# Hybrid attention layer on 8 cores: three of four embedding-gate blocks moved between key and value blocks, sparse heads at a closer spacing

## The chip, the cores and the metric

The kernel runs on the 8 NeuronCores of one Trainium2 chip. Each core computes 128 of the 1024 rows of the output and does so without talking to the others; all run the same program on differently rotated inputs. The metric is the device time of the slowest core, in microseconds (us), as a median of several runs. Each core has TensorE (PE, matrix products), VectorE (DVE), ScalarE (ACT), GpSimd (POOL) and SyncE (SP, which here only issues transfers). The page writes PEld for TensorE's weight loads.

## The reference

One layer; x is 1024 x 2048, all in float32.

```python
proj = x @ w_in + b_in
qa, ka, va, ga, qb, kb, vb, gb, qi, ki, wi = jnp.split(proj, SPLIT_IDX, axis=-1)
ya = chunk_relpos_attention(qa, ka, va, rel_bias)       # 8 heads, band of 9 chunks of 64 keys
qb, kb, qi, ki = rotary of each
yb = indexed_sparse_attention(qb, kb, vb, qi, ki, wi, topk)   # best 256 of 1024 keys by an indexer, 8 heads, one key/value head
y = jnp.concatenate([ya * jax.nn.silu(ga), yb * jax.nn.silu(gb)], axis=-1) @ w_out
ple = jax.nn.sigmoid(x @ w_pg + b_pg) * (p_i @ w_ple)
return layer_norm(ALPHA * x + y + ple, ln_g, ln_b)
```

(The excerpt leaves out reshapes.) `ple` is what the moved blocks compute: the gate `x @ w_pg` with its sigmoid, and the embedding product `p_i @ w_ple`. It depends on nothing that the attention computes.

## The kernel before

**Blocks and slabs.** The weights stream through each core once, as 172 slabs of 128 x 1024 floats (512 KB), after a first phase of 16 transfers of x and of the first weights. The list `BLOCKS` (L75) gives the order. A key or value block of the band heads (K0 to K7, V0 to V7) has 2 slabs; each slab is used for 48 matmuls against 640 rows of x, in 4 sub-steps (`SUBS`), so a K or V block has 8 steps. The other blocks compute 512 output columns for the core's own 128 rows: QI0, QA0/1, QB0/1 (queries), GA0/1, GB0/1 (gates of the two head groups), PG0 to PG3 (the embedding gate) with 8 slabs each, PLE0 to PLE3 (the embedding product) with 1, OA0 to OA3 and OB0 to OB3 (output projection, first and second half of its rows) with 4. There one slab is one step of 6 matmuls of 512 columns.

**Three products for one.** Every float32 operand is split in a high part that TensorE takes at full rate and a low part. For each slab ScalarE makes the high part (L766), and VectorE (L892) or, for one slab in three (`pool_splits`: n % 3 == 2), GpSimd (L567) subtracts it from the raw slab to get the low part. There are 5 raw buffers (`RAW`) and 4 split ones (`SPLIT`), 7 from GB0 on. SyncE issues slab n's transfer once the low part of slab n - 5 is made. The split of slab n + 3 stands on each engine at step n.

**The order by hand.** `make_schedule` (L132) puts all work in one list, `SCHEDULE`, and every engine walks it from top to bottom and picks its part. Step numbers count from 0; a stage with number n stands behind step n. Each of the 16 heads has the stages scores (PE), least (DVE: adds the bias or mask and takes the minimum, L997), exp (ACT, L854), norm (DVE, L1002 and L1004), two turns (PE transposes L684, ACT copies L772, DVE subtracts L898), pv (PE, L756/L757), pv_sum (DVE, L1008 to L1013). The band heads 0 to 7 hang on the V blocks: scores h at step 1 of V h, least, exp and norm one step apart, the turns at steps 6 and 7, the value copy v_evac (L1121) at step 7, and the turning of the values and pv in the block behind, whichever that is. k_evac (ACT L831, DVE L1107) stands at the end of K h. The sparse heads 8 to 15 start at V7's end + 8 + `B_PERIOD[0]` * i // `B_PERIOD[1]` steps, with the offsets of `B_STAGES` (scores 0, least 1, exp 2, norm 3, pv 10, pv_sum 11, y_hi 13, y_lo 14) and `B_TURNS` (6, 8). The 64 picks that find the best 256 keys (L1067, L1062, 8 keys each pair) stand at three of four steps of the K and V blocks from K2 on.

**A gate block.** PG j needs a bias row, which GpSimd loads at the block's fourth step (L535), once the row before it was used; VectorE adds it to the finished bank (`evac`, L969), ScalarE applies the sigmoid one step later (L809, with a table load of its own when exp came before), and VectorE multiplies with the bank of PLE j and adds to the output row (L1082, L1085) two steps behind PLE j. PG j and PLE j use one bank each of a ring of four; a K or V block takes two.

**Where pv_sum lives.** `pv_sum` is one buffer; for the sparse heads ScalarE (y_hi, L877) and VectorE (y_lo, L1148) read it three and two steps after it is written.

Of the kernel before, what the change touches and what calls it, by code (L numbers as in the profile page):

```python
# [30 lines left out]
H_A = 8  # L31
# [40 lines left out]
SUBS = 4  # L72


BLOCKS = (["K0", "V0", "QI0", "QA0", "GA0", "K1", "V1", "K2", "V2", "GA1", "K3", "V3", "QA1",  # L75
           "K4", "V4", "PG0", "PLE0", "K5", "V5", "QB0", "K6", "V6", "K7", "V7", "GB0", "QB1", "GB1",
           "PG1", "PLE1", "PG2", "PLE2", "PG3", "PLE3"]
          + [f"OA{j}" for j in range(4)] + [f"OB{j}" for j in range(4)])
BIASED = [b for b in BLOCKS if b[:2] in ("QI", "QA", "QB", "GA", "GB", "PG")]


def kind(block):
    return block.rstrip("0123456789")


def number(block):
    return int(block[-1])


def slabs_of(block):  # L90
    return {"K": 2, "V": 2, "PLE": 1, "OA": 4, "OB": 4}.get(kind(block), 8)


def steps_of(block):

    subs = SUBS if kind(block) in "KV" else 1
    return [(s, j) for s in range(slabs_of(block)) for j in range(subs)]


FIRST_SLAB, _n = {}, FIRST_ITEMS  # L100
for _b in BLOCKS:
    FIRST_SLAB[_b], _n = _n, _n + slabs_of(_b)
# [8 lines left out]
_count, _last, _ring = 0, {}, 0  # L111
for _b in BLOCKS:
    _n = 2 if kind(_b) in "KV" else 1
# [7 lines left out]

B_PERIOD = 55, 8
B_STAGES = {"scores": 0, "least": 1, "exp": 2, "norm": 3, "pv": 10, "pv_sum": 11, "y_hi": 13, "y_lo": 14}
B_TURNS = 6, 8

# [4 lines left out]
def make_schedule():  # L132

    order, start = [], {}
    for b in BLOCKS:
        start[b] = len(order)
# [5 lines left out]

    end = {b: start[b] + len(steps_of(b)) - 1 for b in BLOCKS}

# [4 lines left out]
    stages += [(n, ("dots", h)) for h, n in enumerate(dots)]  # L149
    for b in BLOCKS:  # L150
        what, n = kind(b), number(b)
# [29 lines left out]
    for i in range(H_B):  # L181
        at = e + 8 + B_PERIOD[0] * i // B_PERIOD[1]

# [27 lines left out]
def turn_no(*stage):  # L211
    return TURNS.index(stage)
# [65 lines left out]
def build_program(nc, shapes):  # L278
# [85 lines left out]
    b_hi, b_lo, yb_hi, yb_lo = sem("b_hi"), sem("b_lo"), sem("yb_hi"), sem("yb_lo")  # L364
# [139 lines left out]
    with es, nc.Block() as block:  # L504
# [381 lines left out]
        def _(dve):  # L886
# [118 lines left out]

            def pv(h):
                dve.wait_ge(pv_ok, h + 1)
                ch.link(nc.vector.tensor_copy(pv_sum[:], pv_ps[:, P:2 * P]))  # L1008
                ch.link(nc.vector.tensor_tensor(pv_sum[:], pv_ps[:, 0:P], pv_sum[:], ALU.add))
                dve.wait_ge(turn_read, turn_no("block_turn", g_block(h)) + 1)  # L1010
                at = bass.ts(h % H_A, P)
                y = pv_sum[:] if h >= H_A else y_f[:, at]
                nc.vector.tensor_tensor(y, pv_sum[:], gate_t[:, at], ALU.mult).then_inc(y_ok, 1)  # L1013

            done = 0
            for step in SCHEDULE:
# [27 lines left out]
                elif what == "dots":  # L1044

                    h = step[1]
# [55 lines left out]
                elif what == "k_evac":  # L1102
                    h = step[1]
# [7 lines left out]
                elif what == "v_evac":  # L1111
                    h = step[1]
# [10 lines left out]
                elif what == "v_turn":  # L1123
                    _, h, r = step
# [5 lines left out]
                elif what == "turn":  # L1130
                    _, h, r = step
# [12 lines left out]
                elif what == "y_lo":  # L1144
                    h = step[1]
# [91 lines left out]
```

## Time and profile before

| | |
|---|---|
| median of 3 runs | 641.37 us (641.32 to 641.91) |
| the profiled execution | 638.9 us, core 2, the slowest; the eight cores lie between 628.5 and 638.9 |
| PE / PEld / DVE / ACT / POOL busy | 572.8 / 513.6 / 470.3 / 291.3 / 177.6 us |
| slabs: issue of a transfer to landing | 5.3 us (median) |
| HBM over the span | 174 GB/s |

In core 2 the first phase ends and K0 starts at 77 us; K2 starts at 194 us, V7 ends at 436.5, OA3 at 602.7, OB3 at 626.9, and the layer norm takes the rest. The chain that ended last runs through TensorE for 59% of the span, VectorE 16%, DMA 10%. Busy times overlap between engines, so they don't add up to the span; a wait of an engine that others don't wait for costs nothing. "issue" as a releaser means that the profile shows nothing that ended the wait.

### The profile page before, as it was taken

Reading aid. Unit: us, or ns where it says so; the run is one execution under the profiler, and the core shown is the slowest. Engines: PE = TensorE matmul, PEld = TensorE weight load, DVE = VectorE, ACT = ScalarE, POOL = GpSimd, SP = SyncE. Lnnn points to the kernel's source line nnn. Section 1 sums busy time; section 2 is a strip of 40 time slices with the busy share of each in tenths; the row PEclk is TensorE's granted clock in tenths of the full one; section 3 lists DMA queues with packets and bytes.
Section 4 is the critical chain, followed back from the end, with each engine's and each line's share of the span. In section 5 each row is a group of like instructions: output and inputs, shape, how many; then the busy total and the mean of one; then the engine's idle time right before and its main releaser. Section 6 shows DMA issues by size and latency. Waiting matters only on the chain.

```text
span 638.9 us, 8486 instructions; the slowest of 8 cores (628.5 to 638.9 us)
## 1 busy us (share of the span) xinstructions
PE 572.8 (90%) x3292; PEld 513.6 (80%) x3292; DVE 470.3 (74%) x613; ACT 291.3 (46%) x392; POOL 177.6 (28%) x108
## 2 busy tenths in 40 slices
PE   5969899889999999999997999999858989888882
PEld 5969899656899989989897989998636867666671
DVE  3755762897447788888869778765888798898876
ACT  4534323655522173352443432215565775775460
POOL 2100202543011052041231142113337333433441
PEclk9989999999999999999999999999978999989997
DMA  8887713988122156085383292224875888898761
GB/s 239 203 255 205 236 51 116 263 244 251 64 75 76 57 170 218 34 245 141 102 233 120 68 274 80 75 100 96 263 227 169 221 268 225 239 274 291 252 209 66
DMA packets 32296, 111.74 MB, mean 175 GB/s; under 512 B 3856, under 2 KB 5920, under 8 KB 31872
## 3 DMA queue, kind: packets, MB, share of 16 engines
q1 hardware_dynamic: 29952, 102.32, 51.6%
q0 software_dynamic: 2304, 8.88, 6.3%
q8 instruction: 26, 0.43, 0.3%
q14 instruction: 14, 0.11, 0.1%
HBM read 110.13 MB, written 1.05 MB: 174 GB/s over the span
## 4 chain that ended last, share of the span: by engine, by line
PE 59%; DVE 16%; DMA 10%; issue 7%; ACT 6%; POOL 1%; ACTq 0%; SPq 0%; DVEq 0%
PE banks L606 54%; DMA raw<-in_w_slabs 7%; DVE slab_lo L892 6%; DMA raw<-in_x_t 3%; ACT slab_hi L766 2%; PE banks L684 2%; DVE x_lo L892 2%; ACT x_hi L766 1%; DVE prob_t L898 1%; PE banks L756 1%; PE banks L728 1%; POOL slab_lo L567 1%; PE banks L727 1%; DVE pv_sum L1013 1%; DVE block_row L969 1%
## 5 line engine op out<-in xcount | busy, mean ns | idle before, releaser
L567 POOL TENSOR_TENSOR slab_lo<-raw,slab_hi 128x1024 fp32r<-128x1024 f32 x46 | 116.4, 2531 | 371.6 <-ACT slab_hi L766 371.6
L892 DVE TENSOR_TENSOR slab_lo<-raw,slab_hi 128x1024 fp32r<-128x1024 f32 (+1 forms) x123 | 160.1, 1310 | 66.7 <-ACT slab_hi L766 48.2
L766 ACT CAST slab_hi<-raw 128x1024 fp32r<-128x1024 f32 (+2 forms) x169 | 156.1, 943 | 102.5 <-PE banks L606 43.9
L606 PE MATMUL banks<-x_hi,slab_hi 128*128 128x384 f32 (+1 forms) x512 | 121.9, 314 | 2.4 <-DVE masks_band L926 1.8
L606 PE MATMUL banks<-x_lo,slab_hi 128*128 128x384 f32 (+1 forms) x512 | 119.9, 310 | 0.0
L606 PE MATMUL banks<-x_hi,slab_lo 128*128 128x384 f32 (+1 forms) x512 | 119.8, 310 | 0.0
L606 PE MATMUL banks<-slab_hi,x_hi 128*128 128x512 f32 (+1 forms) x286 | 112.2, 392 | 5.7 <-DVE slab_lo L892 3.0
L606 PE MATMUL banks<-slab_hi,x_lo 128*128 128x512 f32 (+1 forms) x286 | 107.5, 376 | 0.0
L606 PE MATMUL banks<-slab_lo,x_hi 128*128 128x512 f32 (+1 forms) x286 | 107.4, 375 | 0.0
L606 PEld LDWEIGHTS banks<-x_hi,slab_hi 128*128 128x128 f32 x512 | 80.1, 189 | 3.8 <-issue 2.6
L606 PEld LDWEIGHTS banks<-x_lo,slab_hi 128*128 128x128 f32 x512 | 79.8, 189 | 0.0
L606 PEld LDWEIGHTS banks<-x_hi,slab_lo 128*128 128x128 f32 x512 | 79.8, 189 | 0.0
L606 PEld LDWEIGHTS banks<-slab_hi,x_hi 128*128 128x128 f32 x286 | 55.6, 194 | 16.9 <-DVE slab_lo L892 4.5
L606 PEld LDWEIGHTS banks<-slab_hi,x_lo 128*128 128x128 f32 x286 | 55.2, 193 | 9.1
L606 PEld LDWEIGHTS banks<-slab_lo,x_hi 128*128 128x128 f32 x286 | 55.6, 194 | 6.9
L892 DVE TENSOR_TENSOR x_lo<-raw,x_hi 128x1024 fp32r<-128x1024 f32 (+2 forms) x55 | 52.1, 971 | 5.1 <-ACT x_hi L766 4.9
L766 ACT CAST x_hi<-raw 128x1024 fp32r<-128x1024 f32 (+1 forms) x67 | 49.0, 764 | 12.2 <-DMA raw<-in_w_slabs 11.6
L772 ACT CAST prob_t<-banks 128x512 fp32r<-128x512 f32 (+1 forms) x34 | 17.3, 509 | 71.7 <-PE banks L684 71.7
L898 DVE TENSOR_TENSOR prob_t<-banks,prob_t 128x512 fp32r<-128x512 f32 (+1 forms) x34 | 20.1, 590 | 35.4 <-ACT prob_t L772 35.4
L567 POOL TENSOR_TENSOR x_lo<-raw,x_hi 128x1024 fp32r<-128x1024 f32 x12 | 32.2, 2682 | 45.2 <-ACT x_hi L766 45.2
L1067 DVE MAX8 best<-score 128x8 f32<-128x1024 f32 x32 | 39.2, 1224 | 1.9 <-DVE block_row L969 0.2
L1062 DVE MATCH_REPLACE8 score<-best,score 128x1024 f32<-128x1024 f32 x32 | 38.7, 1208 | 0.0
(179 smaller groups left out, 727.0 us busy)
## 6 DMA issues: line engine op xcount, KB each, us to landing
raw<-in_w_slabs SPq DMA_DIRECT2D x172, 512.0 KB, 5.3
raw<-in_x_t SPq DMA_DIRECT2D x16, 512.0 KB, 5.1
bias_row<-in_b_rows POOLq DMA_DIRECT2D x13, 256.0 KB, 7.3
raw<-in_w_first SPq DMA_DIRECT2D x16, 164.0 KB, 4.0
row<-in_x_own POOLq DMA_DIRECT2D x1, 1024.0 KB, 14.8
toeplitz<-in_toep POOLq DMA_DIRECT2D x8, 128.0 KB, 5.3
kv_b<-in_ln_g POOLq DMA_DIRECT2D x1, 1024.0 KB, 10.6
masks_band<-in_ln_b POOLq DMA_DIRECT2D x1, 1024.0 KB, 13.8
```

Of the source, the lines that this page charges most:

```text
L567: nc.gpsimd.tensor_tensor(l, raw[:, done % RAW, at], f(h), ALU.subtract).then_inc(pool_lo_ok, 1)
L606: last = nc.tensor.matmul(o, ll if p == 2 else lh, rl if p == 1 else rh, start=first and p == 0 and opens, stop=final and p == 2 and closes)
L684: last = nc.tensor.transpose(o, t, i)
L727: nc.tensor.matmul(s_ps[:, at], qi[odd][:, t, :], ki_hi[:, at], start=True, stop=False)
L728: last = nc.tensor.matmul(s_ps[:, at], qi[odd][rows, t, :], ki_lo[rows, at], start=False, stop=True)
L756: nc.tensor.matmul(two(pv_ps[:, 0:2 * P]), vh, pt[:, i, :, :], start=i == 0, stop=False)
L766: last = nc.scalar.copy(h, raw[:, n % RAW, at])
L772: last = nc.scalar.copy(dst, src)
L892: last = nc.vector.tensor_tensor(l, raw[:, n % RAW, at], f(h), ALU.subtract)
L898: last = nc.vector.tensor_tensor(dst, src, f(h), ALU.subtract)
L1062: nc.vector.match_replace(out=score[:], in_to_replace=best[:], in_values=score[:], imm_value=TAKEN).then_inc(picked, 1)
L1067: nc.vector.max(best[:], score[:]).then_inc(picked, 1)
```

## The change

A list, a pair of numbers and one wait change. The block list: GA1 goes in front of V2; PG0 with PLE0 from behind V4 to between K3 and V3; PG1 with PLE1 from behind GB1 to between K4 and V4; PG2 with PLE2 to between K5 and V5; PG3 with PLE3 stays behind GB1. The sparse heads' spacing goes from 55/8 to 31/7 steps, so that the last of them still has its pv at the end of OA3. And VectorE waits in pv for the y_lo of the head before.

```diff
-BLOCKS = (["K0", "V0", "QI0", "QA0", "GA0", "K1", "V1", "K2", "V2", "GA1", "K3", "V3", "QA1",
-           "K4", "V4", "PG0", "PLE0", "K5", "V5", "QB0", "K6", "V6", "K7", "V7", "GB0", "QB1", "GB1",
-           "PG1", "PLE1", "PG2", "PLE2", "PG3", "PLE3"]
+BLOCKS = (["K0", "V0", "QI0", "QA0", "GA0", "K1", "V1", "K2", "GA1", "V2", "K3", "PG0", "PLE0", "V3", "QA1",
+           "K4", "PG1", "PLE1", "V4", "K5", "PG2", "PLE2", "V5", "QB0", "K6", "V6", "K7", "V7",
+           "GB0", "QB1", "GB1", "PG3", "PLE3"]
           + [f"OA{j}" for j in range(4)] + [f"OB{j}" for j in range(4)])
...
-B_PERIOD = 55, 8
+B_PERIOD = 31, 7
...
             def pv(h):
                 dve.wait_ge(pv_ok, h + 1)
+                if h > H_A:
+                    dve.wait_ge(yb_lo, h - H_A)
```

The code from there on stands two lines lower (L1067 becomes L1069). On VectorE, before: PG0's sum with the bias (L969), the picks (MAX, MATCH_REPLACE) and the gate (L1082, L1085), and the k_lo of K5 at the end of that block.

```order
291 L969 TENSOR_TENSOR block_row<-banks,bias_row 128x512
292 L892 TENSOR_TENSOR slab_lo<-raw,slab_hi 128x1024
293 L1067 MAX best<-score 128x8
294 L1082 TENSOR_TENSOR block_row<-banks,block_row 128x512
295 L1085 SCALAR_TENSOR_TENSOR row<-row,block_row 128x512
296 L1062 MATCH_REPLACE score<-best,score 128x1024
297 L1067 MAX best<-score 128x8
298 L1062 MATCH_REPLACE score<-best,score 128x1024
299 L1067 MAX best<-score 128x8
300 L1062 MATCH_REPLACE score<-best,score 128x1024
301 L892 TENSOR_TENSOR slab_lo<-raw,slab_hi 128x1024
302 L1107 SCALAR_TENSOR_TENSOR k_lo<-banks,bias_cols,k_hi 128x384
```

After, on VectorE, from the k_lo of K4 on: the six subtractions of PG1, its sum with the bias, and then picks and gate together with the minimum of head 4.

```order
263 L1111 SCALAR_TENSOR_TENSOR k_lo<-banks,bias_cols,k_hi 128x256
264 L892 TENSOR_TENSOR slab_lo<-raw,slab_hi 128x1024 x6
265 L969 TENSOR_TENSOR block_row<-banks,bias_row 128x512
266 L1069 MAX best<-score 128x8
267 L1084 TENSOR_TENSOR block_row<-banks,block_row 128x512
268 L1087 SCALAR_TENSOR_TENSOR row<-row,block_row 128x512
269 L1064 MATCH_REPLACE score<-best,score 128x1024
270 L984 TENSOR_SCALAR masks_band<-masks_band,toeplitz 128x384
271 L985 SCALAR_TENSOR_TENSOR masks_band<-toeplitz,masks_band 128x256
272 L997 ISA banks,low<-banks,masks_band 128x640
```

The gate has moved from a K block to the V block, in front of head 4's minimum, and the k_lo now stands in front of the moved block, not behind the gate.

On VectorE between GB0 and OA3, from the minimum of head 9 (L997, printed as ISA) on, before; the minimum of head 10 comes 17 rows later:

```order
413 L997 ISA banks,low<-banks,score 128x1024
414 L997 ISA low 128x1
415 L892 TENSOR_TENSOR slab_lo<-raw,slab_hi 128x1024
416 L969 TENSOR_TENSOR block_row<-banks,bias_row 128x512
417 L898 TENSOR_TENSOR prob_t<-banks,prob_t 128x4x128
418 L1002 RECIPROCAL inv<-total 128x1
419 L1004 TENSOR_SCALAR y_prob<-y_prob,inv 128x1024
420 L892 TENSOR_TENSOR slab_lo<-raw,slab_hi 128x1024 x2
421 L1008 COPY pv_sum<-banks 128x128
422 L1009 TENSOR_TENSOR pv_sum<-banks,pv_sum 128x128
423 L1013 TENSOR_TENSOR pv_sum<-pv_sum,gate_t 128x128
424 L898 TENSOR_TENSOR prob_t<-banks,prob_t 128x4x128
```

The same place after, again from the minimum of head 9; that of head 10 is the last but one row:

```order
411 L997 ISA banks,low<-banks,score 128x1024
412 L997 ISA low 128x1
413 L898 TENSOR_TENSOR prob_t<-banks,prob_t 128x4x128
414 L892 TENSOR_TENSOR x_lo<-raw,x_hi 128x1024
415 L1103 COPY gate_t<-banks 128x512
416 L1002 RECIPROCAL inv<-total 128x1
417 L1004 TENSOR_SCALAR y_prob<-y_prob,inv 128x1024
418 L892 TENSOR_TENSOR slab_lo<-raw,slab_hi 128x1024
419 L969 TENSOR_TENSOR block_row<-banks,bias_row 128x512
420 L898 TENSOR_TENSOR prob_t<-banks,prob_t 128x4x128
421 L997 ISA banks,low<-banks,score 128x1024
422 L997 ISA low 128x1
```

Between two minima stand 10 rows where 17 stood: fewer subtractions of slabs (one row each in L892), and the parts of two heads are closer interleaved.

## Rows read from the trace of the kernel before

**Rows 1.** The page, first part: busy us, share of the span, instructions.

```profile
PE 572.8 (90%) x3292; PEld 513.6 (80%) x3292; DVE 470.3 (74%) x613; ACT 291.3 (46%) x392; POOL 177.6 (28%) x108
```

**Rows 2.** Windows: stretch, its us, busy us (instructions) by engine, clock, DMA share, GB/s.

```profile
225.60:436.50 210.90, 205.87 (x1298) 195.50 (x1296) 163.41 (x210) 77.06 (x100) 54.86 (x33) 0.99 0.46 141
436.50:602.70 166.20, 139.61 (x685) 112.56 (x684) 139.67 (x156) 108.48 (x133) 68.80 (x37) 0.96 0.79 236
```

**Rows 3.** Windows of QI0, V4, PG0 with PLE0, V5, K6, K7.

```profile
106.50:117.50 11.00, 11.00 (x50) 8.78 (x48) 8.28 (x7) 7.38 (x7) 5.20 (x2) 1.00 0.54 154
296.80:312.30 15.50, 15.50 (x109) 15.50 (x108) 11.20 (x19) 4.30 (x7) 0.00 (x0) 1.00 0.15 52
312.30:327.00 14.70, 14.34 (x71) 11.75 (x70) 13.88 (x15) 9.13 (x11) 8.40 (x4) 1.00 0.64 185
...
341.10:361.80 20.70, 17.23 (x109) 17.00 (x108) 17.05 (x26) 5.58 (x8) 0.00 (x0) 0.92 0.20 70
...
375.50:389.70 14.20, 14.19 (x97) 14.20 (x98) 12.24 (x16) 3.15 (x3) 7.19 (x8) 1.00 0.63 197
405.20:421.10 15.90, 15.90 (x114) 15.90 (x113) 12.10 (x19) 3.02 (x5) 2.90 (x2) 1.00 0.23 75
```

**Rows 4.** Windows of GB0; QB1; PG1, PLE1; PG2, PLE2; PG3, PLE3; OA0 to OA3.

```profile
436.50:455.70 19.20, 16.34 (x85) 12.89 (x84) 14.34 (x17) 11.59 (x16) 7.97 (x4) 1.00 0.76 212
455.70:481.10 25.40, 17.71 (x67) 13.64 (x66) 23.48 (x22) 15.05 (x17) 8.54 (x5) 0.83 0.74 234
...
502.50:521.60 19.10, 17.30 (x90) 14.20 (x90) 17.20 (x19) 14.60 (x18) 6.08 (x4) 1.00 0.81 238
521.60:542.20 20.60, 18.83 (x96) 15.27 (x96) 19.23 (x26) 12.59 (x16) 7.20 (x4) 1.00 0.80 225
542.20:563.30 21.10, 17.59 (x90) 14.06 (x89) 17.21 (x21) 16.68 (x22) 8.61 (x5) 1.00 0.89 233
563.30:602.70 39.40, 33.46 (x168) 27.00 (x167) 33.01 (x39) 24.46 (x30) 16.02 (x8) 0.96 0.85 285
```

**Rows 5.** Groups by form, VectorE, tail: shapes, count, busy us, mean ns, idle before.

```profile
L892 DVE TENSOR_TENSOR slab_lo<-raw,slab_hi 128x1024 fp32r<-128x1024 f32 x27 | 45.1, 1672 | 15.9 <-ACT slab_hi L766 15.9
L892 DVE TENSOR_TENSOR x_lo<-raw,x_hi 128x1024 fp32r<-128x1024 f32 x20 | 30.9, 1544 | 3.8 <-ACT x_hi L766 3.6
...
L1085 DVE SCALAR_TENSOR_TENSOR row<-row,block_row 128x512 f32<-128x512 f32 x3 | 3.4, 1138 | 0.1
```

**Rows 6.** Timeline, VectorE, PG0's end and K5: start us, us, instruction, idle before.

```profile
330.47 0.69 DVE L969 TENSOR_TENSOR block_row<-banks,bias_row 128x512 f32<-128x512 f32 x1 [2.88 <-issue]
...
334.85 1.23 DVE L1067 MAX8 best<-score 128x8 f32<-128x1024 f32 x1
335.99 0.68 DVE L1082 TENSOR_TENSOR block_row<-banks,block_row 128x512 f32<-128x512 f32 x1
336.70 2.88 DVE L1085 SCALAR_TENSOR_TENSOR row<-row,block_row 128x512 f32<-128x512 f32 x1
...
347.66 0.48 DVE L1109 SCALAR_TENSOR_TENSOR k_lo<-banks,bias_cols,k_hi 128x256 fp32r<-128x256 f32 x1
```

**Rows 7.** Timelines of GpSimd and ScalarE at PG0's end.

```profile
321.63 0.55 POOL L535 DMA_DIRECT2D bias_row<-in_b_rows  x1
...
332.63 1.05 ACT L766 CAST slab_hi<-raw 128x1024 fp32r<-128x1024 f32 x1 [7.05 <-DMA raw<-in_w_slabs]
```

**Rows 8.** Timeline of TensorE: scores of head 5, in V5.

```profile
348.24 0.38 PE L606 MATMUL banks<-k_hi,qa_hi 128*128 128x320 f32 x1 [3.47 <-issue]
```

**Rows 9.** Timeline of VectorE in V4.

```profile
298.92 1.22 DVE L1067 MAX8 best<-score 128x8 f32<-128x1024 f32 x1
...
305.49 0.55 DVE L1004 TENSOR_SCALAR y_prob<-y_prob,inv 128x640 f32<-128x640 f32 x1
...
311.34 0.69 DVE L898 TENSOR_TENSOR prob_t<-banks,prob_t 128x512 fp32r<-128x512 f32 x1 [2.77 <-ACT prob_t L772]
```

**Rows 10.** Timeline of TensorE in OB0.

```profile
609.61 0.50 PE L606 MATMUL banks<-slab_hi,x_hi 128*128 128x512 f32 x1 [1.97 <-DVE x_lo L1148]
```

## The prediction

> **What bounds the kernel now.** I read the shares by engine first [rows 1], then the two halves of the span one under the other [rows 2], then single blocks. The page says that the matmuls are busy for 90% of 638.9 us. Split by stage, that has two meanings. From GA1's start to the end of V7 (225.6 to 436.5 us) a slab of 512 KB feeds 48 matmuls; the matmul row is full, VectorE is busy 163.41 of 210.9 us (77%), and the DMA engines are half idle (0.46). From GB0 to the end of OA3 (436.5 to 602.7 us), which I call the tail, a slab feeds 6 matmuls, the eight sparse heads run on top, and VectorE is busy 139.67 of 166.2 us (84%), matmuls 139.61 with gaps, DMA 0.79. In the three stretches of gate blocks of the tail VectorE is at 90, 93 and 82% [rows 4]. So there VectorE sets the pace: each slab costs it a subtraction two times in three, and each head about ten operations.
>
> The Trainium skill (Perfetto Trace Analysis, Identifying the Most-Contended Engine) says that matmul busy time misjudges TensorE and that occupancy is fair for VectorE. The trace agrees in the tail: the weight loads there are busy 112.56 of 166.2 us (68%), less than VectorE.
>
> **What is moved.** PG1, PLE1, PG2, PLE2 (18 slabs) leave the tail and go between K4 and V4, and between K5 and V5; PG0 moves from behind V4 to between K3 and V3, and GA1 from behind V2 to in front of it. Nothing is added but one wait. The eight sparse heads now start every 31/7 = 4.4 steps, not every 55/8 = 6.9.
>
> **Price in the key and value part.** A block of 8 slabs without head work is QI0: 11.0 us, 1.38 us a slab, at full clock and without a stall [rows 3]. Two such blocks and two PLE slabs: 2 x (11.0 + 1.4) = 24.8 us. That is pure TensorE time: the matmul row is already full there, nothing hides it. Transfers for them fit: 18 slabs of 1.84 us each (524 kB at the 285 GB/s of OA [rows 4]) against a DMA share of 0.46. The stages of heads 2 and 4 that stood in GA1 and PG0 now stand in K3 and K5. In PG0 they cost 14.7 - 12.4 = 2.3 us, in a K block K7 - K6 = 15.9 - 14.2 = 1.7 us [rows 3]: 2 x -0.6 = -1.2 us.
>
> **VectorE behind the moved blocks.** In the trace, PG0 ends at 325.7 us (PLE0 at 327.0), but VectorE takes its sum with the bias only at 330.47, after 2.88 us idle [rows 6]; the bias load was issued by GpSimd at 321.63 [rows 7], 8.8 us earlier, so I read the idle time as that load. Then the next subtraction waits for ScalarE, which waited 7.05 us for a slab [rows 7], and the gate (L1085) takes 2.88 us, not the usual 1.14 [rows 5, 6], while GpSimd subtracts. So VectorE makes its first pick of K5 at 334.85, 7.8 us behind the block's start; at its end k_lo is ready only at 348.1 us, and TensorE's scores wait 3.47 us, as I read it for that [rows 6, 8], and then runs V5 at a clock of 0.92: V5 takes 20.7 us where V4 takes 15.5 [rows 3]. That 5.2 us goes away: with PG2 between K5 and V5 the k_lo has 12 us of cover.
>
> But the same lag now stands at the head of a V block, which is the block with the chain scores, minimum, exp, norm, turn. In V4 VectorE starts its part at 298.92 (block start + 2.1), has norm done at 306.0 (+9.2), and waits 2.77 us before the turn at 311.34 (+14.5) [rows 9]; by its own work it was ready at 308.6 (+11.8). After: the last GpSimd subtraction ahead of the bias load is that of the block's slab 5, one step earlier than that of slab 6 before PG0's, and the steps hold no head work; I estimate 7 us after the block's start where it was 9.3, and 8.5 to the sum: block start + 15.5, that is V + 3.1. The sum takes 0.7, so picks start at V + 3.8; add V4's own 9.7 us to the turn and a gate of 1.8 us (0.68 [rows 6] + 1.14 [rows 5]): ready at V + 15.3, 0.8 us late for the turn, which TensorE's next turn and the value copy then wait for. I take 1.5 us for each of V3, V4, V5 and 0.5 for V2: 5 us. The bounds are 0 (V4's slack covers all) and, from VectorE as late as it was in K5 (first pick at 334.85, 7.8 us late) with a gate of 2.88: turn at 7.8 + 9.7 + 3.6 = 21.1 instead of 14.5, 6.6 us, and 1.7 us for the clock, 8.3 us a block, 25 us for three.
>
> The Trainium skill (SBUF — State Buffer, the shared port between VectorE and GpSimd) says that a VectorE instruction with two SBUF inputs and a GpSimd one that reads SBUF exclude one another for a whole instruction. The gate at 2.88 us beside a GpSimd subtraction, and 1.14 on average in the tail, agree [rows 5, 6]. By that rule it speaks against the change: each of the three gates could pay 1.7 us more in the fullest blocks; the sum would then be about 3 us worse.
>
> So this part: 24.8 - 1.2 + 5 - 5.2 = +23.4 us, between +18 and +44.
>
> **What the tail gives back.** 18 slabs are 12 subtractions on VectorE at (45.1 + 30.9) / 47 = 1.62 us [rows 5] = 19.4; two sums with the bias at 0.69 [rows 6] and two gates at 0.68 + 1.14 make 5.0. VectorE's 139.7 become 115.3 us. GB0 keeps its 19.2 us (14.3 busy) [rows 4]. The other stretches were 125.3 busy in 147.0 us, 85%; they become 101.0 busy. If every idle microsecond stays (21.7), they take 122.7 and the gain is 24.3; at 85% they take 118.5, gain 28.5; at the 93% of the best stretch 108.6, gain 38.4. With heads closer together the waits of one head find another's work, and fewer slabs per us leave the DMA further ahead, so I take 87%: 116.1 us, gain 30.9. TensorE is no tighter bound: 139.6 - 18 x 1.38 = 114.8 us of 135.
>
> **The end.** The last head's product with the values now stands one step nearer to OB0's last slab, which already waited 1.97 us for it [rows 10]: a step of 1.4 us more is +1.4.
>
> **The new wait** in pv (yb_lo) is for VectorE's own y_lo of the head before, which stands ahead of it in every case; what is queued behind it is the sum and the following subtraction. 0, at most some 0.1 us a head. The other six head stages keep their distances, and the probabilities' double buffer is free before it is wanted (8 steps against 2 x 4.4 + 2).
>
> **Sum.** -30.9 + 23.4 + 1.4 = -6.1 us on the span. The median of the runs is 641.37, 2.5 above the profiled span, and I keep this offset: 635.3 us.
>
> **Rivals.**
> 1. The tail keeps its idle time. It is made of turn-by-turn waits between ScalarE, VectorE and TensorE, as many for each head as before. Gain 24.3, net -24.3 + 23.4 + 1.4 = +0.5 us: 641.9. For it: QB1 at 92% busy still has TensorE idle and a clock of 0.83 [rows 4]. Against: the gate stretches reach 93% with heads in them.
> 2. Slower: the late sum and gate push the chain in V3, V4, V5 behind TensorE as they did K5. Price 8.3 us each at full size, 25 for 5: the time is 655. The change turns into a loss once a V block waits more than 1.5 + 6.1 / 3 = 3.5 us. For it: the K5 rows; V4 already has 11.20 us of VectorE work in 15.5 [rows 3], and with the sum and the gate 13.7. Against: an earlier bias load, six consecutive slabs without head work, k_evac out of the way. A likely partial form (5 us each) gives 646.
> 3. VectorE truly sets the tail (93% or more): gain 38, and no stall in V: 624.
> 4. The order does not matter, since VectorE's total is unchanged and it bounds both halves: 77 and 84% busy would mean that all but its idle time is conserved. The Trainium skill (Perfetto Trace Analysis, Optimization Strategy) advises interleaving regimes whose most contended engine differs; here it would give little if VectorE is it in both. The full matmul row of the first half says that it is not. It ends where rival 1 ends.
>
> **How the numbers follow.** Forecast (630 to 640): 0.52. Rivals 1 and 4 (640 to 643): 0.17. Rival 2 (643 to 655): 0.22. Rival 3 (under 630): 0.09. A measurement of this kernel tells about 0.2%, 1.3 us, from no change. Faster by more: 0.62; within: 0.13; slower: 0.25. The range leaves out the lower half of rival 3 and the upper part of rival 2: 627 to 649.
>
> **What would show it.** Right: PG1 with PLE1 and PG2 with PLE2 take 12.4 us between K and V with a full matmul row; V3, V4, V5 take 16 to 17.5 us; V5's 3.47 us wait for k_lo is gone; GB0 to OA3 takes 135 us with VectorE at 115 busy. Wrong: V blocks of 20 us or more with TensorE waiting at L684 (rival 2); a tail above 140 us (rival 1); DMA waits of ScalarE inside the moved blocks, which I took as covered; sums with the bias more than 4 us into the V block.

## The result, and the profile after

The kernel after takes 649.06 us (median of 4 runs, 647.35 to 654.07), the kernel before 641.35 us (4 runs, 638.82 to 641.91). The ratio is 1.0138, with a 95% interval of 1.0106 to 1.0170: slower by 1.4%. The forecast was 635.3 us, with a range of 627 to 649.

The spans of the eight cores, with their TensorE clock:

```profile
core 0: 639.8 us, clock 0.973
...
core 2: 637.0 us, clock 0.975
...
core 6: 652.3 us, clock 0.961
```

Before, the cores lay between 628.5 and 638.9 us. The first part of the page (core 6, the slowest) answers to [rows 1]:

```profile
PE 578.5 (89%) x3292; PEld 518.3 (79%) x3292; DVE 460.3 (71%) x613; ACT 292.1 (45%) x392; POOL 177.9 (27%) x108
```

The counts are the same, and VectorE is even 10 us less busy: nothing was added, so the time went into waits and a lower clock. The windows of core 6 say where: GB0 to OA3; then its parts GB0, QB1, GB1, PG3 with PLE3, OA0 to OA3; then OB0 to OB3 (columns as in [rows 2]).

```profile
476.40:617.40 141.00, 116.94 (x576) 95.70 (x575) 114.66 (x140) 85.72 (x111) 53.46 (x30) 0.90 0.68 217
476.40:494.50 18.10, 16.08 (x84) 12.98 (x83) 14.49 (x17) 12.01 (x17) 8.16 (x4) 1.00 0.72 225
494.50:521.90 27.40, 18.53 (x74) 14.34 (x73) 23.93 (x24) 18.23 (x22) 8.42 (x5) 0.81 0.67 219
521.90:546.30 24.40, 20.59 (x107) 17.43 (x106) 15.18 (x22) 9.98 (x15) 12.29 (x10) 0.86 0.61 180
546.30:570.80 24.50, 21.80 (x121) 17.87 (x120) 22.25 (x29) 16.90 (x23) 8.32 (x5) 1.00 0.67 203
570.80:617.40 46.60, 39.94 (x199) 33.07 (x198) 38.80 (x52) 28.60 (x38) 16.26 (x9) 0.89 0.70 238
617.40:640.40 23.00, 22.36 (x98) 17.83 (x97) 15.95 (x16) 10.96 (x11) 9.22 (x4) 1.00 0.42 137
```

Against [rows 2] the tail is 25.2 us shorter, and VectorE's work in it fell from 139.67 to 114.66 us, that is by 25.0: the tail shrank by as much as VectorE's work did. VectorE's idle time stayed at 26.3 us (before 26.5), and the clock fell from 0.96 to 0.90.

Between the key and value blocks, the windows of K2, GA1, V2; PG0, V3; PG1 with PLE1, V4; PG2 with PLE2, V5 of the same core answer to [rows 3]:

```profile
197.60:213.50 15.90, 15.90 (x114) 15.90 (x113) 12.41 (x19) 3.03 (x6) 2.39 (x1) 1.00 0.33 100
213.50:225.20 11.70, 11.20 (x51) 8.76 (x49) 7.46 (x7) 8.04 (x9) 5.52 (x3) 1.00 0.50 148
225.20:243.40 18.20, 16.23 (x112) 16.03 (x112) 14.64 (x21) 7.62 (x9) 2.88 (x2) 1.00 0.50 187
259.20:272.00 12.80, 12.70 (x57) 10.01 (x56) 8.33 (x7) 8.04 (x9) 5.87 (x3) 1.00 0.59 143
272.00:289.70 17.70, 15.90 (x109) 15.46 (x107) 13.22 (x21) 8.66 (x10) 2.40 (x1) 1.00 0.64 209
317.50:335.90 18.40, 13.39 (x57) 9.80 (x56) 11.74 (x11) 8.18 (x10) 6.02 (x3) 1.00 0.75 195
335.90:351.50 15.60, 15.60 (x108) 15.60 (x108) 13.35 (x21) 8.51 (x10) 2.41 (x1) 1.00 0.54 187
367.30:384.30 17.00, 13.05 (x57) 9.82 (x55) 9.70 (x8) 9.09 (x10) 6.24 (x4) 0.97 0.74 219
384.30:402.50 18.20, 18.20 (x107) 18.20 (x107) 14.14 (x21) 7.59 (x9) 2.36 (x1) 0.84 0.39 129
```

The matmul row, full here before, has holes of 5.01 us (18.40 - 13.39) around PG1 and 3.95 around PG2, and V5 runs at a clock of 0.84. Which block pays differs from core to core, so I compare means over the eight cores of each profiled execution. They are worked out from the start of each block's first matmul:

| mean of 8 cores, us | before | after | difference | forecast |
|---|---|---|---|---|
| start to K2 | 194.9 | 194.4 | -0.5 | 0 |
| K2 to the end of V7 | 238.6 | 275.0 | +36.4 | +23.4 |
| tail, GB0 to OA3 | 163.7 | 139.2 | -24.5 | -30.9 |
| OB0 to OB3 | 24.9 | 22.9 | -2.0 | +1.4 |

Together the differences are +9.4 (the forecast -6.1), and the cores' mean span went from 634.1 to 643.4. The 36.4 are: PG1, PLE1, PG2 and PLE2 30.7; V2 +4.8, V3 +1.9, V4 +0.7, V5 -1.0 (+6.4); and the head stages that changed blocks, GA1 -2.0, K3 +1.6, PG0 -2.0, K5 +1.8 (together -0.7 before rounding).

**How V3 stalls.** At the end of PG0 the order of transfers and of engine work meets. In the timelines of GpSimd, ScalarE and VectorE in core 6:

```profile
265.90 0.56 POOL L535 DMA_DIRECT2D bias_row<-in_b_rows  x1
...
274.26 1.05 ACT L766 CAST slab_hi<-raw 128x1024 fp32r<-128x1024 f32 x1 [4.27 <-DMA raw<-in_w_slabs]
...
275.34 1.23 DVE L892 TENSOR_TENSOR slab_lo<-raw,slab_hi 128x1024 fp32r<-128x1024 f32 x1 [3.82 <-ACT slab_hi L766]
276.48 0.68 DVE L969 TENSOR_TENSOR block_row<-banks,bias_row 128x512 f32<-128x512 f32 x1
```

GpSimd issues the bias row 6.7 us into the block; it is 256 KB, as a row is copied to all partitions. Between 262.6 and 271.5 us SyncE issues seven slabs, because a gate block is done with a slab in some 1.4 us, and each slab that is done lets a transfer go. ScalarE then waits 4.27 us for V3's second slab, issued at 266.0 and used at 274.3, VectorE's subtraction behind it 3.82, and the sum with the bias, next in its queue, comes 10.6 us after its load and 6.1 after the block's last matmul. V3 starts with that debt. In the eight cores this slab took 5.2 to 8.6 us from issue to landing, 7.8 in the mean. In V2 a second thing is behind the moved GA1:

```profile
238.49 0.60 PE L684 MATMUL banks<-ident,block_row 128*128 128x128 f32 x4
...
241.06 0.63 PE L684 MATMUL banks<-ident,y_prob 128*128 128x128 f32 x4 [1.97 <-DVE gate_t L1103]
```

GA1's gate row is turned (transposed) in the V block, and the turn of head 2 waits 1.97 us until VectorE has copied it out; in the mean of the cores this wait is 2.9 us.

### The profile page after: what moved, and what is told of

It reads as the page before. It is cut to its first block, busy times and chain, and to the rows that moved or that the text cites. A ratio compares the mean times of both kernels' runs of the same rounds, so it can differ in the third digit from the quotient of the medians.

```text
span 652.3 us, 8493 instructions; the slowest of 8 cores (637.0 to 652.3 us)
## 1 busy us (share of the span) xinstructions
PE 578.5 (89%) x3292; PEld 518.3 (79%) x3292; DVE 460.3 (71%) x613; ACT 292.1 (45%) x392; POOL 177.9 (27%) x108
## 4 chain that ended last, share of the span: by engine, by line
PE 55%; DVE 19%; DMA 12%; ACT 6%; issue 5%; POOL 2%; DVEq 0%; SPq 0%; ACTq 0%
PE banks L606 49%; DMA raw<-in_w_slabs 8%; DVE slab_lo L892 5%; ACT slab_hi L766 3%; DMA raw<-in_x_t 3%; PE banks L684 3%; DVE x_lo L892 2%; PE banks L756 2%; POOL slab_lo L567 2%; DMA bias_row<-in_b_rows 1%; DVE best L1069 1%; DVE score L1064 1%; DVE y_prob L1004 1%; ACT x_hi L766 1%; DVE prob_t L898 1%
## 5 line engine op out<-in xcount | busy, mean ns | idle before, releaser
L567 POOL TENSOR_TENSOR slab_lo<-raw,slab_hi 128x1024 fp32r<-128x1024 f32 x49 | 124.4, 2539 | 382.3 <-ACT slab_hi L766 382.3
L766 ACT CAST slab_hi<-raw 128x1024 fp32r<-128x1024 f32 (+2 forms) x177 | 164.8, 948 | 120.7 <-PE banks L606 55.5
L892 DVE TENSOR_TENSOR slab_lo<-raw,slab_hi 128x1024 fp32r<-128x1024 f32 (+2 forms) x128 | 161.5, 1272 | 81.3 <-ACT slab_hi L766 65.3
L606 PE MATMUL banks<-slab_hi,x_hi 128*128 128x512 f32 (+1 forms) x300 | 117.4, 391 | 8.2 <-DVE slab_lo L892 5.5
L606 PE MATMUL banks<-slab_hi,x_lo 128*128 128x512 f32 (+1 forms) x300 | 113.0, 377 | 0.0
L606 PE MATMUL banks<-slab_lo,x_hi 128*128 128x512 f32 (+1 forms) x300 | 112.9, 376 | 0.0
L606 PEld LDWEIGHTS banks<-slab_hi,x_hi 128*128 128x128 f32 x300 | 58.3, 194 | 21.9 <-DVE slab_lo L892 7.8
L892 DVE TENSOR_TENSOR x_lo<-raw,x_hi 128x1024 fp32r<-128x1024 f32 (+2 forms) x50 | 43.9, 904 | 5.4 <-ACT x_hi L766 5.3
L766 ACT CAST x_hi<-raw 128x1024 fp32r<-128x1024 f32 (+2 forms) x59 | 41.0, 726 | 4.1 <-PE banks L606 3.3
L1069 DVE MAX8 best<-score 128x8 f32<-128x1024 f32 x32 | 39.2, 1224 | 1.9 <-DVE block_row L969 0.2
L1064 DVE MATCH_REPLACE8 score<-best,score 128x1024 f32<-128x1024 f32 x32 | 38.7, 1209 | 0.0
L684 PE MATMUL banks<-ident,y_prob 128*128 128x128 f32 x144 | 24.8, 283 | 12.8 <-DVE prob_t L898 7.9
```

What stands on the lines that cost most here:

```text
L567: nc.gpsimd.tensor_tensor(l, raw[:, done % RAW, at], f(h), ALU.subtract).then_inc(pool_lo_ok, 1)
L606: last = nc.tensor.matmul(o, ll if p == 2 else lh, rl if p == 1 else rh, start=first and p == 0 and opens, stop=final and p == 2 and closes)
L684: last = nc.tensor.transpose(o, t, i)
L766: last = nc.scalar.copy(h, raw[:, n % RAW, at])
L892: last = nc.vector.tensor_tensor(l, raw[:, n % RAW, at], f(h), ALU.subtract)
L1064: nc.vector.match_replace(out=score[:], in_to_replace=best[:], in_values=score[:], imm_value=TAKEN).then_inc(picked, 1)
```

## The experiments

Three questions: is the tail set by VectorE, and what did the closer heads do to it? What makes the V blocks and the moved blocks stall? Is anything gained when that is mended? The ratios are to the kernel before, run beside each.

### The head spacing alone, without any moved block

```diff
-BLOCKS = (["K0", "V0", "QI0", "QA0", "GA0", "K1", "V1", "K2", "GA1", "V2", "K3", "PG0", "PLE0", "V3", "QA1",
-           "K4", "PG1", "PLE1", "V4", "K5", "PG2", "PLE2", "V5", "QB0", "K6", "V6", "K7", "V7",
-           "GB0", "QB1", "GB1", "PG3", "PLE3"]
+BLOCKS = (["K0", "V0", "QI0", "QA0", "GA0", "K1", "V1", "K2", "V2", "GA1", "K3", "V3", "QA1",
+           "K4", "V4", "PG0", "PLE0", "K5", "V5", "QB0", "K6", "V6", "K7", "V7", "GB0", "QB1", "GB1",
+           "PG1", "PLE1", "PG2", "PLE2", "PG3", "PLE3"]
```

(On the kernel after; spacing and the wait in pv stay as in it.)

> Block list of before, with the sparse heads at 31/7 steps and the added wait in pv. Nothing changes before GB0, so only the tail can move. If the tail goes by VectorE's total (theory of the prediction, rival 1), the closer heads only shift the same work forward and the time stays within 1 us of before: 640 to 642.5. If closer heads cost by themselves, because the waits of one head fall into the next one's (rival), the tail gets 3 to 8 us longer: 645 to 650.

Measured: 652.27 us, above the 645 to 650 expected if closer heads cost, ratio 1.0141 (1.0097 to 1.0185); in the means of the cores the tail takes 168.5 us (+4.8) and OB 29.0 (+4.2). Inside the tail, QB1 with GB1 takes 5.3 us more and the PG blocks 10.8, OA 11.1 less. So heads that stand closer do cost by themselves. But part of this price is of another kind: OA and OB are now bare of heads. The groups of ScalarE in core 0 from OA0 to OB3 (577 to 637.5 us), with the idle time in front:

```profile
L766 ACT CAST slab_hi<-raw 128x1024 fp32r<-128x1024 f32 x16 | 16.8, 1051 | 9.1 <-DMA raw<-in_w_slabs 9.0
L766 ACT CAST x_hi<-raw 128x1024 fp32r<-128x1024 f32 x11 | 11.5, 1050 | 15.5 <-DMA raw<-in_w_slabs 15.5
```

ScalarE waits 24.5 us for slabs here, and TensorE stands idle for 11.2 of the 60.4 us. A step without a head takes TensorE 1.36 us (OA0 and OA1 take 5.44 each), and a slab in that time would be 385 GB/s (524 kB in 1.36 us), where this stretch moved 222 to 309. The kernel after has its heads in OA and doesn't pay this part (OB 22.9 us).

### VectorE's load in the tail cut, on both kernels

From GB0 on, VectorE subtracts half of the columns of each of its slabs (the other half of the low parts is left stale, so the results are not the reference's):

```diff
                 for at, h, l in item_parts(n):
+                    if n >= LATE_SLAB:
+                        at, h, l = slice(0, COL), h[:, 0:COL], l[:, 0:COL]
                     last = nc.vector.tensor_tensor(l, raw[:, n % RAW, at], f(h), ALU.subtract)
```

> The kernel before; from GB0 on VectorE subtracts only 512 of the 1024 columns of its slabs (the other half of the low parts is stale, so the result is not the reference's). That takes some 0.6 to 0.8 us off 47 subtractions, 28 to 37 us of VectorE in the tail. If VectorE's total sets the tail (prediction's main theory), the tail falls by 20 us or more, to 144 or less. If the tail goes by the turn by turn waits of the heads (rival), it falls by under 12 us.

> The same for the changed kernel: 36 subtractions in the tail, 22 to 28 us of VectorE less. If VectorE's total sets the tail there, it falls from 139 to 122 or less. If the chain of one head sets it, now that the heads stand at 4.4 steps, the tail falls by under 8 us, less than in the kernel before, since the chain is a larger part of it.

Measured: on the kernel before 631.82 us, ratio 0.9843 (0.9809 to 0.9877); on the kernel after 641.32, ratio 0.9991 (0.9967 to 1.0014). GB0 to OA3 in the slowest core, on the kernel before:

```profile
440.20:601.40 161.20, 140.09 (x684) 114.86 (x683) 108.06 (x157) 109.38 (x133) 66.20 (x37) 0.95 0.86 245
```

and on the kernel after:

```profile
475.50:603.90 128.40, 111.80 (x575) 92.12 (x574) 94.16 (x140) 85.26 (x110) 49.19 (x29) 0.95 0.75 229
```

VectorE works 31.6 us less on the kernel before, and the mean tail is 8.1 us shorter; on the kernel after 20.5 less and 11.4 shorter, more than the 8 expected there of a tail set by the heads' chain and less than the 17 of one set by VectorE. Of each microsecond taken off VectorE, a quarter shows in the tail before, half after. So VectorE alone did not set the tail before, for all its 84%. The cut is large, and these are averages over it: the DMA share of the kernel before rose from 0.79 to 0.86, so its first microseconds may have been worth more than its last. The Trainium skill (Perfetto Trace Analysis, Identifying the Most-Contended Engine) advises optimizing the engine of the highest occupancy first. The trace agrees only in part: 31.6 us gave 8.1.

The chain within the tail points the same way. By line, as shares of the tail, on the kernel before (core 2):

```profile
by line: DMA raw<-in_w_slabs 21.0%; issue 18.8%; DVE slab_lo L892 12.9%; ACT slab_hi L766 6.7%; PE banks L606 5.9%; DVE x_lo L892 4.7%; ACT x_hi L766 3.0%; DVE pv_sum L1013 2.6%; DVE prob_t L898 2.3%; ACT y_prob L854 2.3%; ACT L854 2.2%; DV
```

and on the kernel after (core 6):

```profile
by line: PE banks L606 25.2%; issue 11.6%; DVE x_lo L892 7.8%; PE banks L684 6.2%; DMA raw<-in_w_slabs 5.4%; ACT slab_hi L766 4.8%; PE banks L756 4.8%; DVE slab_lo L892 4.4%; DVE pv_sum L1015 3.2%; DVE prob_t L898 3.0%; DVE y_prob L1004 2.9
```

Before, the slab transfers lead with 21.0%, subtractions of slabs hold 17.6; after, transfers are down to 5.4%. That the DMA would get ahead was right. I read the rest as time lost to TensorE at a clock of 0.90 and to the turns (L684); no run separates the two.

### The bias rows loaded at the block's first step, on both kernels

```diff
-                if s == (3, 0) and b in BIASED[1:]:
+                if b in BIASED[1:] and s == ((0, 0) if b in ("GA1", "QA1", "QB0", "PG0") or kind(b) == "PG" and BLOCKS.index(b) < BLOCKS.index("V7") else (3, 0)):
                     bias_load(b)
```

On the kernel after for GA1, PG0, QA1, PG1, PG2 and QB0, on the one before for GA1, QA1, PG0 and QB0.

> The changed kernel, with the bias rows of GA1, PG0, QA1, PG1, PG2 and QB0 loaded at the block's first step, not at its fourth. If the late bias row holds VectorE and with it the slabs (theory), VectorE's sum with the bias stands within 2 us of the block's last matmul, the 36 us that the key and value part has grown by (mean of the cores) shrink to 26 to 29, and the time falls by 7 to 10 us to 639 to 642. If the burst of nine slabs is at fault (rival), V4 and V5 still wait for slabs, and the time falls by at most 3 us.

> The kernel before, with the bias rows of GA1, QA1, PG0 and QB0 loaded at the block's first step. If the late bias row was what made VectorE late in K5 (theory), V5's wait for k_lo (1.4 us in the mean of the cores, 3.5 in the slowest) goes and V5 takes 15.5 us; the time falls by 1.5 to 3 us. If VectorE was late there for another reason, nothing changes within 1 us.

Measured: on the kernel after 644.46 us, ratio 1.0019 (0.9997 to 1.0041), on the one before 645.78, ratio 1.0076 (1.0053 to 1.0098). The same edit gives 9.5 us between K2 and V7 on the one (265.5 for 275.0) and costs 2.5 on the other (241.1 for 238.6). On the kernel after V3, V4 and V5 fall to 15.5 us, V2 to 17.2, PLE1 to 1.5. On the kernel before V5 is mended too (15.5 for 17.5), but the blocks right behind a gate block now wait (K3 and K4 0.4 us each, PLE0 0.9, K5 0.8), so that from start to start GA1 grows from 13.3 to 13.9 and PG0 to 14.3. I had expected 1.5 to 3 us less there, not 0.8% more.

The same edit does not mean the same moment. Where a gate block stands behind a K block, GpSimd reaches the load early: on the kernel after, the rows of GA1 and PG0 are issued 4.3 us before their block starts, those of PG1 and PG2 2.7 and 7.1 before. Behind a V block they come 4.2 us after the start (QB0's 2.4): on the kernel before for GA1, QA1 and PG0, on the kernel after for QA1, which grows from 13.3 to 14.1. There the slabs themselves are needed at once, and 256 KB of bias among them comes at their cost.

### GA1 behind V2 again, alone and with the early bias rows

```diff
-BLOCKS = (["K0", "V0", "QI0", "QA0", "GA0", "K1", "V1", "K2", "GA1", "V2", "K3", "PG0", "PLE0", "V3", "QA1",
+BLOCKS = (["K0", "V0", "QI0", "QA0", "GA0", "K1", "V1", "K2", "V2", "GA1", "K3", "PG0", "PLE0", "V3", "QA1",
```

> The changed kernel with GA1 behind V2 as before. In V2 of the changed kernel TensorE waits 2 to 3 us for the copy of GA1's gate rows, and V2 takes 18 to 22.5 us where it took 15.5. If that is the cause there, V2 is back at 15.5, GA1 at 13.3, and the time falls by 2 to 5 us to 644 to 647. If V2 was only the place where the lag of VectorE showed, the waits reappear in V3 and the fall is under 1.5 us.

> The changed kernel with both mends: bias rows at the first step, GA1 behind V2. If the excess in the key and value part over the bare 24.8 us is the late bias rows plus V2, that part is 262 to 264 us in the mean of the cores (238.6 before), V2 back at 15.5, and the time is 641 to 644, level with before. The tail stays at 139 us, since it has nothing to do with either; a rival in which lag of VectorE is carried into the tail would shorten it as well.

Measured: alone 646.23 us, ratio 1.0075 (1.0048 to 1.0103); with the early rows 644.47, ratio 1.0029 (0.9999 to 1.0058). Alone, V2 is back at 15.5 us (20.3) and K2 to V7 takes 269.8 (-5.2). With both it takes 265.8, no better than the early rows alone and above the 262 to 264 expected: the two mends overlap in V2, whose 4.8 us fall to 1.7 by the early rows alone, and in GA1 behind V2 the early row costs what it did on the kernel before (K3 waits 0.4).

### The slabs of the key and value part transferred by half

From GA1 to QB0 each transfer brings half of a slab; the other half of the buffer keeps old values, so the results are not the reference's.

```diff
                     src, w = io["w_slabs"][n - FIRST_ITEMS], SLAB
+                    if FIRST_SLAB["GA1"] <= n < FIRST_SLAB["K6"]:
+                        src, w = src[:, 0:SLAB // 2], SLAB // 2
```

> The changed kernel; the slabs from GA1 to QB0 are transferred by half (512 of 1024 columns; the other half of the raw buffer keeps old values), so their products are wrong, while all other work is the same. If the burst of transfers causes the waits (rival), the slab waits of PG1, PLE1, V4 and V5 go, the bias rows land in 5 us, and the time falls by 8 to 12 us to 637 to 641. If the bias row alone is at fault, the same fall could come through it, and only the waits in front of V4 and V5 tell; if VectorE's own work in V2 and V3 is at fault, those keep their 2 to 5 us and the fall is 4 to 6 us.

Measured: 640.10 us, ratio 0.9958 (0.9931 to 0.9986); K2 to V7 takes 263.7 us. V3 is at 15.5 and V4 and V5 too, V2 at 17.1 with 0.9 us of wait. With half of the bytes nothing is left of the stalls in V3 to V5, although the bias rows are still loaded late; and with early rows nothing was left of them either, although the slabs were whole. So it takes both, the burst of slabs and a bias row inside it. What V2 keeps is 0.9 of its 2.9 us of wait for the copy of GA1's gate row (1.0 with the early rows).

### The bias rows one block ahead, on both kernels

The row of a gate block is loaded at the fifth step of the key or value block in front (the first of its second slab), once the row before was used. On the kernel after, GA1 also stands behind V2 again.

```diff
+AHEAD = ("GA1", "QA1", "QB0", "PG0", "PG1", "PG2")
...
-                if s == (3, 0) and b in BIASED[1:]:
+                i = BLOCKS.index(b)
+                if s == (1, 0) and kind(b) in "KV" and BLOCKS[i + 1] in AHEAD:
+                    bias_load(BLOCKS[i + 1])
+                if s == (3, 0) and b in BIASED[1:] and b not in AHEAD:
                     bias_load(b)
```

> The changed kernel with GA1 behind V2 and with each bias row of the key and value part loaded one block ahead: at the fifth step of the K or V block in front, when few slabs are under way. Loading at the block's first step took V3 and V5 back to 15.5 us but left 0.7 to 1.1 us of waits for slabs in K4 and PLE1. If those came from the bias row and the slabs sharing the DMA (theory), they go too, the key and value part falls from 265.8 to 261 to 263 us in the mean of the cores, and the time to 639 to 642. If they belong to nine slabs in 12 us, they stay, and the time is 643 to 645.

> The kernel before with the same loads one block ahead. At the block's first step they made it slower (645.8): GA1, QA1, PG0 and PLE0 waited for slabs. One block ahead, the row competes with nothing: if sharing was the reason (theory), V5 is at 15.5 and PG0 at 13.3, and the time falls by 1 to 3 us below before. If any earlier bias load harms, it stays above.

Measured: on the kernel after 639.74 us, ratio 0.9957 (0.9928 to 0.9986); on the kernel before, with the same load and nothing else, 638.75, ratio 0.9954 (0.9927 to 0.9980). Windows of V2, V3, V4 and V5, then K2 to V7, of the kernel after so mended (core 7):

```profile
215.40:230.90 15.50, 15.50 (x109) 15.50 (x108) 11.17 (x19) 4.30 (x7) 0.00 (x0) 1.00 0.11 34
271.75:287.20 15.45, 15.45 (x108) 15.45 (x107) 13.28 (x21) 6.33 (x8) 2.91 (x2) 1.00 0.58 199
328.10:343.60 15.50, 15.50 (x108) 15.46 (x107) 12.85 (x21) 7.61 (x9) 2.40 (x1) 1.00 0.52 178
373.10:388.70 15.60, 15.55 (x107) 15.55 (x107) 14.14 (x21) 7.61 (x9) 2.89 (x2) 1.00 0.62 200
199.50:462.90 263.40, 261.42 (x1625) 245.27 (x1623) 205.49 (x266) 106.80 (x134) 73.12 (x42) 1.00 0.49 159
```

The matmul row is full, at full clock. K2 to V7 takes 262.5 us in the mean: 12.5 us are gone, 5.2 of them as with GA1 back alone and 7.3 more with the six loads, and what is left over the kernel before with the same load (236.5, V5 at 15.5) is 26.0 us for the moved blocks. VectorE in V3, with the sum and the gate, 13.28 us of 15.45, is no bound. The sum still comes when it can, at the block's end, only on time (lines stand six lower in this kernel):

```profile
271.43 1.23 DVE L898 TENSOR_TENSOR slab_lo<-raw,slab_hi 128x1024 fp32r<-128x1024 f32 x1 [0.15 <-ACT slab_hi L772]
272.57 0.68 DVE L975 TENSOR_TENSOR block_row<-banks,bias_row 128x512 f32<-128x512 f32 x1
```

V3's second slab was issued 265.6 us into the run, as in the kernel after (266.0), and used at 270.4 instead of 274.3: 4.8 us, not 8.3, with no bias row beside it (in the mean of the cores 5.0, not 7.8). The times of the two mended kernels can't be told apart, and the means say why: all that the move gives in the tail (138.7 for 164.8 us, 26.1) it takes in front of it (26.0). The simplest version that is this fast is the kernel before with the bias rows a block ahead, 0.46% faster than the kernel before.

### One of the moved blocks back in the tail

```diff
-           "K4", "PG1", "PLE1", "V4", "K5", "PG2", "PLE2", "V5", "QB0", "K6", "V6", "K7", "V7",
-           "GB0", "QB1", "GB1", "PG3", "PLE3"]
+           "K4", "PG1", "PLE1", "V4", "K5", "V5", "QB0", "K6", "V6", "K7", "V7",
+           "GB0", "QB1", "GB1", "PG2", "PLE2", "PG3", "PLE3"]
...
-B_PERIOD = 31, 7
+B_PERIOD = 40, 7
```

(On the kernel with the bias rows a block ahead.)

> As the first of these three, but PG2 and PLE2 go back behind GB1, and the sparse heads stand at 40/7 = 5.7 steps, not 4.4. The key and value part loses 12.4 us or a little more. If closer heads cost (the dense heads alone made the kernel before 9 us slower), the tail grows by less than 12.4 us, by 8 to 11, and the time falls by 1 to 4 us against the first. If a slab costs the same in both parts and the spacing costs nothing, the time is the same within 1 us.

Measured: 641.22 us, ratio 0.9989 (0.9959 to 1.0019): K2 to V7 250.3 us (-12.2), the tail 150.5 (+11.8). So nothing is gained by this middle. The two halves of the edit aren't separated: with the heads at 40/7 QB1 with GB1 takes 45.8 us where it took 51.5, but PG2, now the block behind GB1, takes 24.6 where the block in that place (PG1) took 17.9 in the kernel before; 3.2 of them are a wait of TensorE's turn for the copy of GB1's gate row.

## Why the prediction was wrong

**Forecast: 30.9 off the tail, 23.4 on in front, 635.3 us. Measured: 24.5 and 36.4, 649.06 us.** The sign came out wrong through two sums, about 6 us in the tail and 13 in front. The 13 are in the main three terms, in means of the cores: the moved blocks took 30.7 us, not 24.8 (5.9, of which 4.4 are stalls, counted at nothing as "transfers for them fit", and 1.5 a price set too low); V2 lost 4.8 us, not 0.5 (4.3); and V5 had 2.0 us to give back, not 5.2 (3.2). The other terms are within 0.8 us.

1. *The moved blocks cost 24.8 us of TensorE time, and nothing hides them*: right, but for 1.5 us. They take 26.3 us almost without stalls (the kernel with the rows ahead), 1.5 more than the price, and with the stages that changed blocks K2 to V7 grows by 26.0.
2. *Their transfers fit*: wrong as I used it. The mean DMA share of 0.46 was true for the half as a whole. A gate block draws its slabs at the pace of TensorE: in PG0 of core 6 seven of them and the bias row were issued within 9 us. In core 6 TensorE waits 2.1 us in front of V4 and 3.8 in front of V5 for their first slabs, for which ScalarE had waited 3.9 and 6.0 us: 2.1 of the hole of 5.01 us above, and nearly all of the one of 3.95. Of the first hole, 0.8 and 1.7 us inside PG1 (at 322.6 and 325.9) are another thing. They end with VectorE's subtractions, four of which take 6.8 us beside one of GpSimd, while ScalarE waits for TensorE and not for a transfer:

```profile
321.34 6.81 DVE L892 TENSOR_TENSOR slab_lo<-raw,slab_hi 128x1024 fp32r<-128x1024 f32 x4
321.66 3.15 POOL L567 TENSOR_TENSOR slab_lo<-raw,slab_hi 128x1024 fp32r<-128x1024 f32 x1 [6.68 <-ACT slab_hi L766]
324.36 1.05 ACT L766 CAST slab_hi<-raw 128x1024 fp32r<-128x1024 f32 x1 [1.42 <-PE banks L606]
```

The stalls of both kinds are 4.4 of the 5.9 us that the moved blocks take above 24.8, since 1.5 stay without them.

3. *VectorE behind the moved blocks: 1.5 us for each of V3, V4, V5 and 0.5 for V2*: failed for V2. Above 15.5 us V3, V4 and V5 took 1.9, 0.8 and 1.0 us, 3.7 for a forecast of 4.5: that size held, but not by the mechanism as worked out. The bias row was issued when I said (6.7 for 7 us); its sum came not 8.5 us later but 7.5 to 10.9 behind PG0's load, and in four cores 13 behind PG1's, up to 6.4 us behind the block's last matmul. The lag I had taken from before was itself at the mercy of the burst. The gate, on the other hand, took 0.69 us in each of V3, V4 and V5 in all cores, where I had put 1.14 and feared 2.88. V2 took 4.8 us above 15.5: 3.1 of them go with early bias rows, the same late sum, now of GA1, and for the rest GA1 in front of it brings its gate row's turn and copy into the fullest block, instructions that I had not counted as moved.
4. *V5's 5.2 us go away*: right in kind, wrong in size. The cause was read rightly: with earlier bias rows the kernel before has its V5 at 15.5 us in both runs. But the slowest core stood for all: the mean V5 was 17.5 us, so 2.0 was to be had; and V5 got 1.0 of a stall of its own back.
5. *VectorE's work falls from 139.7 to 115.3 us*: right, 114.66. *At 87% busy this is 116.1 us for the stretches*: this step failed, they took 122.9 (141.0 - 18.1). What stayed is the idle time, as rival 1 had it: 26.3 us for 26.5. That VectorE set the pace was my reading of its 84%; the halved subtractions gave back a quarter of what they took off it.
6. *The end, +1.4*: wrong in sign, -2.0. The last head's wait moved into OA3, where TensorE's turn waits 3.14 us, and OB runs full.
7. *The new wait in pv at 0*: no wait of VectorE that ends with y_lo shows in the trace, but no run takes it out, so its price wasn't measured. (`pv_sum` is read by y_hi two steps and by y_lo three steps after it is written; the text on the kernel before has the two the other way round.)

Two figures in the rivals are off: rival 3, with a gain of 38.4 us and no stall in V, adds up to 623 us, not 624; and three gates at 1.7 us more are 5.1 us, not about 3. Neither changes the forecast.

So it was rivals 1 and 2 in one: tail idle kept (24.3 off, 24.5 measured) and stalls in front. Those came to 8.5 us in the four V blocks, over half of them in V2, and 4.4 in the moved blocks, not to 5 in each of V3, V4 and V5, so rival 2's 646 lies near the result partly by luck. Each had a chance of its own, and I gave none to both at once, though nothing ties them together.

**Why closer heads cost.** The waits of the kernel after from QB1 to OA3 (core 6): us in total, times, longest.

```profile
PEld banks L684 <- issue: 19.4, 7, 6.0
...
PE banks L684 <- DVE prob_t L898: 16.7, 6, 5.6
DVE prob_t L898 <- ACT prob_t L772: 12.1, 6, 4.3
```

The longest of them, in QB1, in VectorE's timeline:

```profile
508.16 2.58 DVE L892 TENSOR_TENSOR slab_lo<-raw,slab_hi 128x1024 fp32r<-128x1024 f32 x1 [1.74 <-ACT slab_hi L766]
510.67 3.36 DVE L892 TENSOR_TENSOR x_lo<-raw,x_hi 128x1024 fp32r<-128x1024 f32 x1
513.95 0.68 DVE L1089 TENSOR_TENSOR block_row<-block_row 128x512 f32<-128x512 f32 x1
514.55 1.22 DVE L997 CUSTOM_DVE_ANT_0 banks<-banks,score 128x1024 f32<-128x1024 f32 x1
...
515.70 0.68 DVE L898 TENSOR_TENSOR prob_t<-banks,prob_t 128x512 fp32r<-128x512 f32 x1
```

ScalarE has copied head 8's turned probabilities at 510.5, but VectorE takes them at 515.70: behind a slab, GB0's gate (L1089) and the minimum of head 9. TensorE's next turn waits 5.57 us for it, and its matmuls then start 0.43 us apart instead of 0.23 for 3 us (516.5 to 519.5); the clock of QB1 is 0.81. On the kernel before the same two subtractions took 2.56 and 3.38 us, but the probabilities came right behind the gate, as the minimum of head 9 stood two steps later; TensorE's longest wait for them in this stretch was 3.9 us. So one head's stage stands in front of another's wait, on the same queue, where I expected it to fill that wait. This reading is argued from the trace; no run moved a turn alone, and the minimum itself takes 1.2 us. What the runs do show is the sum: QB1 with GB1, two blocks that nothing moved, takes 46.2 us before and 51.3 to 51.5 in every kernel with the spacing of after and whole subtractions, wherever its PG blocks stand, and 45.8 with the heads at 40/7. The closer heads also bring a little more work into the two blocks, 179 matmuls for 165, but VectorE's is the same, 39.1 for 38.7 us (windows of cores 6 and 2).

The long subtraction is the shared port again: at 510.19 GpSimd subtracts for 2.76 us. The Trainium skill (SBUF — State Buffer, SBUF: two separate sides) lets only one of the two have that port, for a whole instruction. The trace agrees: 3.36 us here, 1.21 for the same subtraction by itself. It stood there before, too, and is no part of the difference.

## What to carry to other kernels

Price a moved block by its burst, not by the mean DMA share: list the transfers that its steps release within ten microseconds, small ones too, and load what is small a block ahead (here 7.3 us by six rows). Look in the trace when a load was really issued: the same place in the list meant 4.3 us before a block in one kernel and 4.2 us into it in the other. Take the price of a stall from the mean of the cores, not from the slowest one. Before trusting an engine's busy share as the bound of a stage, read the chain of that stage alone: here it named the slab transfers at 21% and VectorE's subtractions of slabs at 17.6. Where two rivals can hold at once, price their sum too.

## What the runs showed of the hardware that was not expected

With a 256 KB row issued by GpSimd among slabs of 512 KB, a slab issued 0.1 us later landed after 7.8 us in the mean of the cores (5.2 to 8.6), and after 5.0 without the row. The same row moved to the block's first step took one kernel from 1.0138 to 1.0019 of the time before, where most of the rows then went out ahead of their block, and the other from 1 to 1.0076, where they went out inside it. And heads do cover DMA: from OA0 to OB3 without heads ScalarE waited 24.5 us for slabs (23.6 in the mean of the cores), and in the kernel after, whose bytes were the same, 1.4 in the mean.
